# State space in chunks of four tokens, modulation on turned rows, decode attention between the prompt's steps

### What is the reference?

```python
def hybrid_layer(x, c, past, ...):
    n_seq, t_len, _ = x.shape
    mod = jnp.einsum('nd,de->ne', jax.nn.silu(c), ada_w) + ada_b
    sh1, sc1, g1, sh2, sc2, g2 = [m[:, None, :] for m in jnp.split(mod, 6, axis=-1)]
    h = rmsnorm(x, norm1_g) * (1 + sc1) + sh1
    z = jnp.einsum('ntd,de->nte', h, w_in)          # columns q | k | v | u
    ...
    att = dilated_attn_prompt(q, k, v, rel_bias)    # 512 prompt tokens, 8 heads x 64
    ...
    att = dilated_attn_decode(q, k_all, v_all, rel_bias)   # 8 sequences x 4 tokens, cache
    ...
    ssm_y, hT_re, hT_im = s5_branch(u, h0, ...)
    mixed = jnp.concatenate([rmsnorm(att, attn_out_g), rmsnorm(ssm_y, ssm_out_g)], axis=-1)
    x = x + g1 * jnp.einsum('nte,ed->ntd', mixed, w_out)
    h2 = rmsnorm(x, norm2_g) * (1 + sc2) + sh2
    x = x + g2 * hier_moe(h2, ...)                  # 16 experts, top 2 of one group of 4
    return x, (k_new, v_new, hT_re, hT_im)

def s5_branch(u, h0, a_re, a_im, log_dt, b_re, b_im, c_re, c_im, d_skip, glu_a, glu_b):
    n_seq, t_len, _ = u.shape
    uf = u.astype(F32).reshape(n_seq, t_len, SSM_GROUPS, SSM_GROUP_CH)
    ...
    bu_re = jnp.einsum('ntgc,gpc->ntgp', uf, bbar_re)
    bu_im = jnp.einsum('ntgc,gpc->ntgp', uf, bbar_im)
    if h0 is not None:
        h0_re, h0_im = h0[0].astype(F32), h0[1].astype(F32)
        bu_re = bu_re.at[:, 0].add(abar_re * h0_re - abar_im * h0_im)
        bu_im = bu_im.at[:, 0].add(abar_re * h0_im + abar_im * h0_re)
    a_r = jnp.broadcast_to(abar_re, bu_re.shape)
    a_i = jnp.broadcast_to(abar_im, bu_im.shape)
    _, _, h_re, h_im = lax.associative_scan(_complex_affine_combine, (a_r, a_i, bu_re, bu_im), axis=1)
    y = (jnp.einsum('ntgp,gcp->ntgc', h_re, c_re.astype(F32))
         - jnp.einsum('ntgp,gcp->ntgc', h_im, c_im.astype(F32))
         + d_skip.astype(F32) * uf)
    y = jax.nn.gelu(y)
    y = (jnp.einsum('ntgc,gce->ntge', y, glu_a.astype(F32))
         * jax.nn.sigmoid(jnp.einsum('ntgc,gce->ntge', y, glu_b.astype(F32))))
    return y.reshape(n_seq, t_len, SSM_WIDTH).astype(u.dtype), h_re[:, -1], h_im[:, -1]
```

### Which lines change?

The state-space part works on chunks of four tokens: u is projected so that the four tokens of a chunk lie under one another on the partitions (32 channels x 4), the input matrix holds the powers of the transition for each place in the chunk, the scan goes over 128 chunks, and the output is the sum of a matmul within the chunk (`km`) and two on the states at chunk borders (`cq`). It goes in six batches of two or three state tiles, between the projections of q, k and v. Tokens are kept in four groups (token modulo 4). The norm is only scaled by its root before the turn; shift and scale of the first norm are applied after it, as per-partition numbers (the sample tokens' as a broadcast). Only four pieces of `ada_w` come ahead of the projections; the other eight come in halves between them. v is projected turned and then turned back. Decode attention's keys and values come as pieces by block over four sequences, through three slots, and its steps lie between the steps of prompt attention (keys of the first four sequences between the bias tiles ahead of it). In prompt attention the scores have one pair of PSUM banks, not two. Core of the diff:

```diff
+CT = 4
+NCH = SEQ // CT
+NCOL = NSEQ + NCH
+BATCH = ((0, 3), (3, 3), (6, 3), (9, 3), (12, 2), (14, 2))
...
+            slot, _ = RING_AT["kv", i]
+            if i == 0:
+                sp.wait_ge(s("ada"), N_ADA)
+            elif i == 1:
+                sp.wait_ge(s("z"), 16)
+            elif i < 6:
+                sp.wait_ge(s("kvu"), i - 1)
+            elif i == 6:
+                sp.wait_ge(s("z"), 24)
...
+        kv(0)
...
+        sp.wait_ge(s("glut"), 16)
+        sp.wait_ge(s("sm"), HEADS // 2 * QT)
+        for n in (6, 7, 8, 9):
+            first_half(n)
...
+            sl_, n = batch(b)
+            cs, sn, h = cosT[:, sl_, :], sinT[:, sl_, :], hb[b % 2]
+            gr, gi = xr[b % 2][:, 0:n, :], xi[b % 2][:, 0:n, :]
+            hr, hi = h[:, 0, 0:n, NSEQ + 1:NCOL + 1], h[:, 1, 0:n, NSEQ + 1:NCOL + 1]
+            pool.wait_ge(s("scan"), b + 1)
+            if b >= 2:
+                pool.wait_ge(s("yp"), b - 1)
+            tt(hr, gr, cs, ALU.mult)
+            o(tt(hi, gr, sn, ALU.mult))
+            o(tt(gr, gi, sn, ALU.mult))
+            o(tt(gi, gi, cs, ALU.mult))
+            tt(hr, hr, gr, ALU.subtract)
...
+        for k in range(4):
+            ins = f(hT[:, k, :, NSEQ:NCOL], hT[:, k, :, NSEQ:NCOL], ACT.Identity,
+                    scale=modT[:, NC * (8 + k):NC * (8 + k) + 1], bias=modT[:, NC * k:NC * k + 1])
+        ins.then_inc(s("act_prep"), 1)
...
-            A = modP[:, 1, :] if j < QT else modS[:, 1, :]
-            stt(out=hb[0:w, j % 2, :], in0=xt[0:w, j, :], scalar=stat[0:w, 56 + j:57 + j], in1=A,
-                op0=ALU.mult, op1=ALU.mult).then_inc(s("hA"), 1)
+            ts_(xt[0:w, j, :], xt[0:w, j, :], stat[0:w, 56 + j:57 + j], None, ALU.mult).then_inc(s("h"), 1)
...
+        for k in range(4, KD):
+            stt(out=hT[:, k, :, NSEQ:NCOL], in0=hT[:, k, :, NSEQ:NCOL], scalar=modT[:, NC * (8 + k):NC * (8 + k) + 1],
+                in1=modT[:, NC * k:NC * k + 1].unsqueeze(2).broadcast_to([P, CT, NCH]), op0=ALU.mult, op1=ALU.add)
...
+        def turn_in(b):
+            sl_, n = batch(b)
+            cs, sn = cosT[:, sl_, :], sinT[:, sl_, :]
+            re, im = [ps[:, 4 + c, 0:NCOL * n].rearrange("p (a b) -> p a b", a=n) for c in range(2)]
+            bre, bim = re[:, :, NSEQ:NCOL], im[:, :, NSEQ:NCOL]
+            xr_, xi_ = xr[b % 2][:, 0:n, :], xi[b % 2][:, 0:n, :]
+            dve.wait_ge(s("xp"), b + 1)
+            if b >= 2:
+                dve.wait_ge(s("hout"), b - 1)
+            tt_(xr_, bre, cs, ALU.mult)
+            tt_(ta[:, 0:n, :], bim, sn, ALU.mult)
+            tt_(xi_, bim, cs, ALU.mult)
+            tt_(tb[:, 0:n, :], bre, sn, ALU.mult)
+            v.tensor_copy(xs[:, 0, sl_, :], re[:, :, 0:NSEQ])
+            v.tensor_copy(xs[:, 1, sl_, :], im[:, :, 0:NSEQ]).then_inc(s("buread"), 1)
+            dve.wait_ge(s("buread"), b + 1)
+            tt_(xr_, xr_, ta[:, 0:n, :], ALU.add)
+            o(tt_(xi_, xi_, tb[:, 0:n, :], ALU.subtract))
+            for i in range(n):
+                m = mag4[:, sl_.start + i:sl_.start + i + 1].broadcast_to([P, NCH])
+                for a in (xr_, xi_):
+                    ins = v.tensor_tensor_scan(a[:, i, :], m, a[:, i, :], 0.0, ALU.mult, ALU.add)
...
+        for b in range(6):
+            turn_in(b)
+            if b >= 3:
+                gelu(b - 3)
...
-        for i in range(16):
-            n, part = divmod(i, 4)
-            if i == 8:
...
+        def u_in(b):
+            sl_, n = batch(b)
+            r = ring_wait(pe, "U")
+            if b >= 2:
+                pe.wait_ge(s("ue"), b - 1)
+            for i in range(n):
+                c0 = 32 * (sl_.start + i)
+                for k in range(KD):
+                    for j in range(CT):
+                        ins = mm(ps[32 * j:32 * j + 32, b % 2, NCOL * i:NCOL * (i + 1)],
+                                 r[:, 512 * k + c0:512 * k + c0 + 32], hT[:, k, j, :], start=k == 0, stop=k == KD - 1,
+                                 tile_position=(0, 32 * j))
+            ins.then_inc(s("u"), 1)
...
+        def km_in():
+            pe.wait_ge(s("dve_prep"), CQ3)
+            pe.wait_ge(s("btTe"), 8)
+            pe.wait_ge(s("dve_prep"), DBIAS)
+            for g in range(4):
+                for i in range(4):
+                    t4 = 4 * g + i
+                    for n in range(2):
+                        for t in range(CT):
+                            ins = mm(ps[32 * t:32 * t + 32, 4 + g, P * i + 32 * t:P * (i + 1)],
+                                     bpad[n][:, t4, 96:128],
+                                     cq[n][:, t4, 0:CT - t, :].rearrange("p a b -> p (a b)"),
+                                     start=n == 0, stop=n == 1, tile_position=(0, 32 * t))
...
+        def x_in(b):
+            sl_, n = batch(b)
+            pe.wait_ge(s("ue"), b + 1)
+            if b == 0:
+                pe.wait_ge(s("act_prep"), KME)
+            else:
+                pe.wait_ge(s("buread"), b)
+            for c in range(2):
+                for i in range(n):
+                    ins = mm(ps[:, 4 + c, NCOL * i:NCOL * (i + 1)], bp[c][:, sl_.start + i, :],
+                             up[:, sl_.start + i, :], start=True, stop=True)
+            ins.then_inc(s("xp"), 1)
...
+        def y_out(b):
+            sl_, n = batch(b)
+            pe.wait_ge(s("hout"), b + 1)
+            if b == 0:
+                pe.wait_ge(s("dve_prep"), KMD)
+            if b >= 2:
+                pe.wait_ge(s("gel"), b - 1)
+            for i in range(n):
+                t = sl_.start + i
+                out = ps[:, 6 + b % 2, NCOL * i:NCOL * (i + 1)]
+                mm(out, km[:, t, :], up[:, t, :], start=True, stop=False)
+                for c in range(2):
+                    ins = mm(out, cq[c][:, t, 1:CT + 1, :].rearrange("p a b -> p (a b)"), hb[b % 2][:, c, i, 0:NCOL],
+                             start=False, stop=c == 1)
+            ins.then_inc(s("yp"), 1)
...
+        pe.wait_ge(s("act_prep"), HMA)
+        pe.wait_ge(s("dve_prep"), HMD)
+        u_in(0)
+        ada_half(0)
+        u_in(1)
+        ada_half(1)
+        km_in()
+        for b in range(2, 6):
+            u_in(b)
+            ada_half(b)
+        pe.wait_ge(s("dve_prep"), CQ4)
+        x_in(0)
+        for c in range(4):
+            z_half(2 * c)
+            ada_half(6 + 2 * c)
+            z_half(2 * c + 1)
+            ada_half(7 + 2 * c)
+            x_in(c + 1)
+            if c >= 2:
+                y_out(c - 2)
+        for c in range(4):
+            z_half(8 + 2 * c)
+            if c == 0:
+                ada_half(14)
+            z_half(9 + 2 * c)
+            if c == 0:
...
+        def glu_in(n):
+            if n == 0:
+                pe.wait_ge(s("pool_prep"), GLUB)
+                pe.wait_ge(s("gel"), 6)
+                pe.wait_ge(s("adae"), 8)
+            if n >= 2:
+                pe.wait_ge(s("glug"), n - 1)
+            cols, rows = (slice(NSEQ, NCOL), P) if n < 8 else (slice(0, NSEQ), NSEQ)
+            for i in range(2):
+                t = 2 * (n % 8) + i
+                ins = mm(ps[0:rows, 2 + n % 2, :].rearrange("p (a i e) -> p a i e", i=2, e=32)[:, :, i, :], up[:, t, cols],
+                         glu2[:, t, :, :].rearrange("p a b -> p (a b)"), start=True, stop=True)
+            ins.then_inc(s("glut"), 1)
...
+        z_two(8)
+        for n in range(3):
+            glu_in(n)
+        z_two(9)
+        v_t(0)
+        for n in range(3, 7):
...
+        for h in range(2):
+            flip(h)
+        for n in range(13, 16):
+            glu_in(n)
+        for h in range(2, HEADS):
+            flip(h)
+            if h % 2 == 0:
+                dec_keys(0, h // 2 - 1)
+        dec_keys(0, 3)
+        pe.wait_ge(s("glug"), 16)
...
-                pe.wait_ge(s("dve_prep"), BUS)
+                pe.wait_ge(s("ssTe"), 4)
             if st >= 3:
                 pv(st - 3)
             if 2 <= st < NST + 2:
                 probs_t(st - 2)
             if st < NST:
                 scores(st)
+            if st == 1:
+                dec_probs_t(0)
+            if st == 2:
+                ssm_samples_t()
+            if 2 <= st < 6:
+                dec_keys(1, st - 2)
+            if 9 <= st < 13:
+                dec_values(0, st - 9)
+            if st == 13:
+                dec_probs_t(1)
+            if 14 <= st < 18:
...
-        KEY_STEPS = {0: (0, 0), 1: (0, 1), 10: (1, 0), 11: (1, 1)}
-        VALUE_STEPS = {5: (0, 0), 6: (0, 1), 14: (1, 0), 15: (1, 1)}
-        for i in range(16):
-            s5_in(i)
-            if i == 2:
-                pe.wait_ge(s("ctn"), 1)
```

More of the change, by code:

```diff
@@ L96, with _ring_turns @@
 SLOT = 4096
-R1 = 4
+R1 = 3
 R2 = 6
[L99 to L104, removed]
+N_ADA = 12
+CT = 4
+NCH = SEQ // CT
+NCOL = NSEQ + NCH
+BATCH = ((0, 3), (3, 3), (6, 3), (9, 3), (12, 2), (14, 2))
+N_KV = 16
+def _ring_turns():
+    seq = [("a0", 0), ("a1", 1), ("a2", 2), ("a3", 0), ("U", 1), ("Q", 0), ("K", 1), ("V", 0)]
```

(262 more changed lines are left out.)

1266 lines of the change are left out of this document (539 added, 727 removed).

### What did one profiled run look like?

The page is one execution under the profiler, slowest core; times in us unless marked ns, Lnnn a source line. Parts: engine busy times, 40 slices in busy tenths (PEclk is TensorE's granted clock), DMA queues, the critical chain, the costliest instruction groups (busy, mean ns, idle before and its releaser), DMA issues.

```text
span 1001.3 us, 11305 instructions
## 1 busy us (share of the span) xinstructions
PE 742.6 (74%) x4478; PEld 442.8 (44%) x4478; DVE 361.5 (36%) x754; ACT 150.4 (15%) x318; POOL 223.5 (22%) x337
## 2 busy tenths in 40 slices
PE   1545799999876877565686995399669999997900
PEld 1434687485644664544342554244224444433300
DVE  2104123310253699999621545511001111110028
ACT  1032000002245110001030211001001011010032
POOL 1206200001383376766600000100000000000053
PEclk9677899998598759696777985599889999999965
DMA  9979910145100782425135239579999963999752
GB/s 297 383 161 373 391 44 9 65 158 176 66 7 1 167 359 109 187 75 220 57 124 114 70 130 329 207 248 318 385 407 396 366 242 104 387 395 396 311 200 89
DMA packets 85515, 213.40 MB, mean 213 GB/s; under 512 B 3916, under 2 KB 13292, under 8 KB 83253
## 3 DMA queue, kind: packets, MB, share of 16 engines
q1 hardware_dynamic: 74182, 183.14, 51.1%
q0 software_dynamic: 5232, 19.02, 5.9%
q10 hardware_dynamic: 6048, 10.51, 2.9%
HBM read 198.73 MB, written 19.17 MB: 218 GB/s over the span
## 4 chain that ended last, share of the span: by engine, by line
PE 47%; DVE 19%; DMA 12%; SPq 9%; issue 6%; POOL 3%; ACT 2%; ACTq 0%; DVEq 0%; POOLq 0%
PE ps L2176 12%; PE ps L1838 9%; PE ps L2216 7%; DMA ring<-in_ada_w 6%; SPq L554 5%; PE ps L2078 5%; DMA whalf<-in_w_down 4%; PE ps L1821 3%; DVE s_gi L1342 3%; DVE s_xi L1329 2%; PE ps L1747 2%; DVE s_gr L1340 2%; DMA ring<-in_w_in 2%; SPq L509 2%; SPq L483 1%
## 5 line engine op out<-in xcount | busy, mean ns | idle before, releaser
L2176 PE MATMUL ps<-whalf,xgT 128*128 128x512 f32 (+2 forms) x576 | 175.5, 624 | 16.0 <-DMA whalf<-in_w_up 12.0
L2176 PEld LDWEIGHTS ps<-whalf,xgT 128*128 128x128 f32 (+2 forms) x576 | 67.4, 159 | 116.2 <-issue 111.3
L2216 PE MATMUL ps<-whalf,aT 128*128 128x512 f32 (+2 forms) x288 | 88.1, 632 | 13.0 <-DMA whalf<-in_w_down 11.2
L1838 PE MATMUL ps<-hT,ring 128*128 128x272 f32 x384 | 90.2, 398 | 2.1 <-DMA ring<-in_w_in 2.1
L1838 PEld LDWEIGHTS ps<-hT,ring 128*128 128x128 f32 x384 | 73.9, 193 | 18.1 <-issue 2.6
L2078 PE MATMUL ps<-ring,mixT 128*128 128x512 f32 x128 | 63.2, 655 | 9.4 <-DVE pt L1470 9.2
L1758 PE MATMUL ps<-ring,silu_c 128*32 128x128 f32 x768 | 35.6, 362 | 43.2 <-DMA ring<-in_ada_w 41.5
L738 POOL DMA_INDIRECT xg<-h_d,gidx x12 | 11.5, 955 | 244.4 <-PE ps L1747 211.1
L2216 PEld LDWEIGHTS ps<-whalf,aT 128*128 128x128 f32 (+2 forms) x288 | 33.4, 160 | 60.7 <-issue 58.3
L1758 PEld LDWEIGHTS ps<-ring,silu_c 128*32 128x32 f32 x768 | 31.2, 148 | 46.6 <-issue 31.8
L2078 PEld LDWEIGHTS ps<-ring,mixT 128*128 128x128 f32 x128 | 26.6, 212 | 44.1 <-issue 33.8
(11 more groups left out here) (375 smaller groups left out, 1116.4 us busy)
## 6 DMA issues: line engine op xcount, KB each, us to landing
whalf<-in_w_gate SPq DMA_DIRECT2D x32, 1024.0 KB, 10.0
whalf<-in_w_up SPq DMA_DIRECT2D x32, 1024.0 KB, 14.7
whalf<-in_w_down SPq DMA_DIRECT2D x32, 1024.0 KB, 16.2
ring<-in_ada_w SPq DMA_DIRECT2D x12, 2048.0 KB, 19.5
ring<-in_cache_k SPq DMA_DIRECT2D x8, 1792.0 KB, 7.7
ring<-in_cache_v SPq DMA_DIRECT2D x8, 1792.0 KB, 15.2
ring<-in_w_in SPq DMA_DIRECT2D x4, 2048.0 KB, 18.5
y_d<-ysb ACTq DMA_DIRECT2D x12, 512.0 KB, 6.3
```

The costliest lines, as they stand in the source:

```text
L1838: ins = mm(out, r[:, 512 * k + P * c:512 * k + P * (c + 1)], hT[:, k, cols], start=k == 0, stop=k == KD - 1)
L2176: ins = mm(out[cols, :], xgT[b][:, k, cols], r[:, 512 * (k % 4):512 * (k % 4 + 1)], start=k == 0, stop=k == KD - 1, **tile_at(m_, n))
L2216: ins = mm(ps[cols, 6 + n2, :], aT[:, t % 2, c, cols], r[:, c0:c0 + 512], start=c == 0, stop=c == 3, **tile_at(m_, n))
```

### How fast was the old version?

| what | before |
|---|---|
| median time of 3 runs | 1004.01 us |
| profiled execution: its own time / its span | 1003.11 us / 1001.3 us |
| TensorE (PE) busy | 742.6 us, 74% |
| VectorE (DVE) busy | 361.5 us, 36% |
| ScalarE (ACT) busy | 150.4 us, 15% |
| GpSimd (POOL) busy | 223.5 us, 22% |
| DMA moved | 213.40 MB, mean 213 GB/s |
| chain that ended last | PE 47%, DVE 19%, DMA 12%, SyncE's queue (SPq) 9%, issue 6% |

### What was expected?

TensorE bounds the projections, VectorE the state-space stage, which mostly goes (177 us). Projections from 82, attention near 298, output projection near 400 us, some 107 earlier, give about 890; predicted 885 us, 8 in 10 between 850 and 930.

### Did it help?

The edit saved 14.9% of the run time.

The kernel takes 855.15 us (median of 4 runs, 854.29 to 857.07), beside 1004.71 us before (4 runs, 1003.82 to 1005.75). The ratio is 0.8514, 95% interval 0.8494 to 0.8533, about 150 us less.

A forecast was written before the change was run, and what follows sets the result against it.

The forecast's parts named there:

- the second norm and the experts only shift: From the second norm's row loads on: loads behave as before, slightly slower; the expert stage, bound by weight transfers, just shifts.
- Four column tiles side by side: u projection on TensorE: four 32-wide matmuls run side by side, so u takes 33 us.
- Fit under the projections: State-space scan over 128 chunks leaves about a quarter of VectorE's and GpSimd's work, which fits under the projections.
- Start of the projections: Projections start at 82 us instead of 112.68, since eight of twelve modulation weight pieces move behind.
- 216 us: Projections' start to attention: u 33, q/k/v 91, late modulation 16, chunk work and gate 43, v turns 5, bias/keys/waits 28 us.
- the term that was mis-sized: Prompt attention: its 56 us grow to about 90, with some 25 us of decode matmuls, score-bank waits and crowded cache loads.
- its other causes: Prompt attention's growth besides decode matmuls: some waits from the single pair of score banks, and crowded cache loads; not sized separately.
- The norms behind the steps: Between prompt attention and the output projection: 10 us of norms, with the output projection starting near 400 us.
- The length of the stage removed: State space and decode attention after prompt attention, until the output projection at 506.72 us: the change removes most, about 177 us.
- A slowing of the second norm's loads under prefetched weights: Loading the second norm's rows should behave as before, slightly slower under prefetched expert weights; no size given.
- The other side: Batches wait on three engines, TensorE stalls at halved clock, decode waits for cache slots: 1015 us; slower overall given 0.04.
- The cache loads: Decode's cache loads, formerly spread over the long stage, now crowd prompt attention, part of its growth to about 90 us.

### Why was the prediction right, and where its terms were off?

**The main cause.** The state-space part of the prompt no longer stands alone on the path. Scanning over 128 chunks of four tokens, not 512 tokens, cut its vector work: VectorE's products, sums and scans took 151 us before and 45 us after, GpSimd's products and sums 93 and 34 us. Nearly all that is left lies under the projections, where TensorE sets the time anyway. Between prompt attention and the second norm the kernel lost 185.1 of 201.4 us. Both halves are needed: with VectorE's and GpSimd's work put back to its old amount in the new place the kernel took 954.35 us, 99.2 us more than 855.15; with the reduced work put in one stretch after q and k it took 902.93 us, 47.8 us more. Decode attention, the other work of that stretch, also needs its new place: put behind prompt attention's steps, not between them, the kernel took 895.68 us, 40.5 us more. That the second norm and the experts only shift was forecast and is what the profile shows: 120.1 and 359.6 us, beside 119.9 and 359.9 us.

**Four column tiles side by side.** The forecast put u's matmuls at 33 us, since four 32-wide matmuls would run together. They took 33.8 us of TensorE's time, in 1024 records, two to a matmul: 0.26 us for four matmuls of 136 columns together, where one full-width matmul of 136 columns takes 0.23 us in the same kernel. The Trainium skill, "TensorEngine Tiling (Array Packing)", section "Performance Considerations", gives four-fold column tiling for 32 columns of the stationary side; this trace agrees, 0.26 us for four matmuls.

**Fit under the projections.** The forecast said that a quarter of VectorE's and GpSimd's work would be left and would fit. By columns it is a quarter on VectorE but three eighths on GpSimd (six products and sums of 2,048 columns for four of 8,192). It fits: from 125 to 200 us TensorE was busy 25.00 of every 25 us. The old amount does not fit: with it put back VectorE was busy 24.69 of 25 us, TensorE 9.14. One piece stays on the path, which the forecast did not name: the norm of the state-space output, on ScalarE and VectorE, takes 11 us (273.93 to 284.99) ahead of the first step of prompt attention, and TensorE waits 6.4 us there.

**Start of the projections.** The forecast was 82 us; it was 73.67 us. Its reason, that eight of twelve pieces of the modulation weight move behind, is one cause: with these pieces ahead of the projections, through the same two half slots, the projections started at 132.46 us and the kernel took 37.1 us more. A second, which it did not name, is that the modulation rows are no longer read back there: in the chain of before SyncE's queue does this from 57.67 to 72.31 us. How the 39.0 us of the earlier start divide between the two is not shown. From the start of the projections to prompt attention's first long steps the forecast gave 216 us; the chain has 212 us (73.67 to 285.75).

**Prompt attention, the term that was mis-sized.** The forecast let its 56 us grow to about 90 us, by some 25 us of decode matmuls, by waits for the scores' single pair of banks and by cache loads. From the second step's scores to the last pair's output it took 73.4 us (285.75 to 359.1), 55.8 us before. With decode behind the steps the same stretch took 65.8 us, so decode costs 7.6 us there, not 25. In the twelve steps from the first pair's output to the last it costs 2.6 us (44.5 us without it, 47.1 us with it), while TensorE's busy time goes from 30.2 to 41.5 us: most of its matmuls fill time in which TensorE would wait.

The 10.0 us of growth that remain without decode are about what the forecast left for its other causes (90 less 56 and 25), but their cause stays open. With decode behind the steps, three waits of 3.3 us for the one bank of the outputs in PSUM, where TensorE's matmuls write, which the forecast did not name, agree in size. TensorE's own wait for the scores' banks was 0.2 us in the twelve steps; but VectorE waited 4.6 us for scores there, 0.2 us before, and TensorE's matmuls took 4.6 us longer than before, at a granted clock of 0.85 where it was 0.95. No run separates these. The norms behind the steps took 15 us, not 10, and the output projection started at 374.2 us, not near 400.

**The length of the stage removed, the other mis-sized term.** The forecast took the stage to end where the output projection began in before, at 506.72 us, and to be worth 177 us. But that first piece of the projection did not lead on: the tail of the state-space part (gate, sums of squares) ran on, and the loading of the second norm's rows, which sets the next start, waited for it until 521.55 us. Of that tail of 15 us all but 1 us was gained too.

**The bridge.** In the profile's span the forecast's terms give 894.6 us: 400, and the 494.6 us that before has from its output projection on. The span of after is 855.1 us, 39.5 us less. Of this 26 us lie ahead of the output projection: attention started 12 us earlier than forecast, took 17 us less, the norms 5 us more, and 2 us are rounding (the terms add up to 398). The other 14 us are the tail (146.1 us gained at the loading of the rows, 132.5 at the output projection's start). In the kernel's own time the sum, 1004.01 less 107, is 897 us; the forecast said about 890 and then 885 and gave no reason for either step. They went the right way by luck and leave 30 us between 885 and 855.15, which lies 5 us above the lower end of the range. A slowing of the second norm's loads under prefetched weights, forecast as slight, did not show: 24.35 us from the first of them to the first join, 24.12 before.

**The other side.** The forecast's strongest contrary case, stalls between the projections and decode waiting for cache, was put at 1015 us because the 177 us would come back; 885 and 177 make 1062, so that figure does not follow. The case did not occur: TensorE had no gap from 125 to 200 us, at a clock of 1.00.

**The cache loads.** The forecast had them crowd prompt attention. They do (272 GB/s from 285.75 to 359.14 us, 3 GB/s in the same steps before), but they stay hidden: TensorE waits for no piece of the cache within the steps, and ahead of them 3.3 us in all for pieces of keys, 1.8 us at the longest. With decode put behind the steps, its loads no longer hidden, the kernel took 40.5 us more.

### What carries over to other kernels?

A stage in which a vector engine is full and TensorE waits can be hidden under a stage in which TensorE is full, but only when its work fits there: cut the work first, then look at the busy time of both engines in the window that is to take it. When a stage on the path is to go, size it by the event that starts the next stage, not by the first matmul that happens to run early. And matmuls laid between steps that wait on one another cost little here, 7.6 us for decode; that what they take away there, a second PSUM bank, costs more is possible, but no run shows it.

### What did the runs show of the hardware that was not expected?

VectorE's operations on two SBUF inputs became much slower while GpSimd worked. Timeline of the changed kernel, with the columns start us, us, engine, line, operation, out<-in:

```profile
125.61 0.54 DVE L1457 TENSOR_TENSOR s_xr<-ps,cosT 128x384 f32<-128x384 f32 x1
...
128.23 0.55 DVE L1465 TENSOR_TENSOR s_xi<-s_xi,s_tb 128x384 f32<-128x384 f32 x1
...
130.42 0.40 DVE L1469 TENSOR_TENSOR_SCAN s_xi<-mag,s_xi 128x128 f32<-128x128 f32 x1
134.54 0.56 DVE L1457 TENSOR_TENSOR s_xr<-ps,cosT 128x384 f32<-128x384 f32 x1 [3.72 <-PE ps L2016]
...
137.22 1.35 DVE L1465 TENSOR_TENSOR s_xi<-s_xi,s_tb 128x384 f32<-128x384 f32 x1
...
139.55 1.11 DVE L1469 TENSOR_TENSOR_SCAN s_xi<-mag,s_xi 128x128 f32<-128x128 f32 x1
```

```profile
133.84 1.00 POOL L691 TENSOR_TENSOR state<-s_xr,cosT 128x384 f32<-128x384 f32 x1
134.80 1.01 POOL L692 TENSOR_TENSOR state<-s_xr,sinT 128x384 f32<-128x384 f32 x1
...
136.96 1.19 POOL L694 TENSOR_TENSOR s_xi<-s_xi,cosT 128x384 f32<-128x384 f32 x1
138.24 1.11 POOL L695 TENSOR_TENSOR state<-state,s_xr 128x384 f32<-128x384 f32 x1
139.30 1.07 POOL L696 TENSOR_TENSOR state<-state,s_xi 128x384 f32<-128x384 f32 x1
```

The sum of two tiles in SBUF (the core's working memory) took 0.55 us alone and 1.35 us beside GpSimd's operations, the scan 0.40 and 1.11 us; the product with one input from PSUM (where TensorE's matmuls write) took 0.54 us alone and 0.56 us beside GpSimd's products at 133.84 and 134.80 us, so it was not touched. The Trainium skill, "SBUF — State Buffer", section "SBUF: two separate sides", says that VectorE with two SBUF inputs and a GpSimd operation that reads SBUF take one shared pair of ports in turn, each for a whole instruction; this trace agrees, with a scan of 0.40 us that lasts as long as one of GpSimd's operations, 1.07 to 1.11 us. In the projections this costs nothing, as TensorE is the limit there. In the state-space stage of before, which VectorE sets, it was on the path: there the second sum of two SBUF tiles of 512 columns took 1.55 us in the mean, the product with one input from PSUM 0.67 us.
